# Rows of the second expert table gathered two half rounds behind the first, instead of four

## The diff under test

The lag of `v` behind `u` becomes two rounds. The step at which query products begin to be woven in, which was tied to the lag, stays at 4. Everything that is counted with LAG follows: there are 146 steps in place of 148, and the sum of a finished tile is taken three steps after its last round in place of five.

```diff
 HALF = 4
-LAG = 4
+LAG = 2
+RAMP = 4
@@
 def layer_query(step):
-    return step % 2 == 0 and LAG <= step and step // 2 + 6 < 2 * HEADS
+    return step % 2 == 0 and RAMP <= step and step // 2 + 6 < 2 * HEADS
```

## The program it belongs to

```python
idx, g = peer_retrieve(hf, w_q, sub_keys)        # 8 heads x 16 picks a token
def block(args):
    xb, ib, gb = args
    u = u_emb[ib].astype(jnp.float32)            # gathered rows, 2048 floats each
    act = jnp.einsum("nd,nhkd->nhk", xb.astype(jnp.float32), u)
    wgt = jax.nn.gelu(act, approximate=False) * gb
    v = v_emb[ib].astype(jnp.float32)            # gathered rows again
    return jnp.einsum("nhk,nhkd->nd", wgt, v)
```

## Baseline

| | value |
|---|---|
| time, median of 3 runs | 3820.39 us (3816.16 to 3825.04) |
| profiled execution, time / span | 3814.39 us / 3812.5 us |
| busy: PE / DVE / ACT / POOL | 75% / 63% / 17% / 52% |
| DMA queue of the gathers | 1208.62 MB in 1152 gathers, 75.8% of 16 engines |
| DMA queue of the weights | 196.39 MB, 12.6% |
| mean rate over the span | 369 GB/s |
| in 33 of 40 slices of the span, the DMA share in tenths is | 9 |
| granted TensorE clock, mean | 0.889 |

### One profiled run, no edit

How to read it: one execution, slowest core, us unless ns; L and a number is a source line. 1 busy time by engine, 2 the same in 40 slices (tenths; PEclk the granted TensorE clock), 3 DMA queues, 4 the chain that set the end, 5 groups by cost and what they waited for, 6 DMA issues and landing times.

```text
span 3812.5 us, 29979 instructions
## 1 busy us (share of the span) xinstructions
PE 2853.5 (75%) x10504; PEld 1626.6 (43%) x10504; DVE 2404.7 (63%) x3321; ACT 650.7 (17%) x1569; POOL 1989.6 (52%) x1620
## 2 busy tenths in 40 slices
PE   4555985777666778888987788888877687666667
PEld 2223762333222325666644456664644342222222
DVE  7997057667776556566466676665456666565653
ACT  6663020110000101221010012221010111000000
POOL 5886016655666554434455554345455555555662
PEclk8777997988888999999998999999988899888888
DMA  2002349999999999999999999999999999999998
GB/s 97 14 12 78 134 175 396 419 423 423 421 424 425 427 427 426 422 422 415 425 427 420 427 422 416 423 422 424 427 427 417 420 396 427 427 427 427 427 427 326
DMA packets 197785, 1407.01 MB, mean 369 GB/s; under 512 B 21984, under 2 KB 26336, under 8 KB 26864
## 3 DMA queue, kind: packets, MB, share of 16 engines
q0 software_dynamic: 166064, 1208.62, 75.8%
q1 hardware_dynamic: 31296, 196.39, 12.6%
q10 hardware_dynamic: 288, 0.18, 0.0%
HBM read 1401.86 MB, written 3.24 MB: 369 GB/s over the span
## 4 chain that ended last, share of the span: by engine, by line
DMA 42%; PE 20%; POOL 17%; DVE 13%; issue 6%; ACT 2%; POOLq 0%; DVEq 0%; ACTq 0%
DMA arena<-in_v_dram,arena 27%; DMA arena<-in_u_dram,arena 13%; PE ps L668 12%; PE ps L615 6%; POOL arena L556 6%; POOL arena L545 5%; DMA W<-in_slabs_dram 3%; DVE arena L1438 3%; DVE X L1466 1%; POOL arena L485 1%; POOL arena L487 1%; POOL arena L463 1%; POOL arena L491 1%; PE ps L680 1%; DVE arena L1371 1%
## 5 line engine op out<-in xcount | busy, mean ns | idle before, releaser
L668 PE MATMUL ps<-arena 128*128 128x512 f32 x3584 | 1810.1, 662 | 683.1 <-DMA arena<-in_v_dram,arena 524.9
L1438 DVE CUSTOM_DVE_ANT_0 arena<-arena,HN 128x2048 f32<-128x2048 f32 x576 | 1311.7, 2291 | 1083.6 <-DMA arena<-in_u_dram,arena 1082.8
L556 POOL DMA_INDIRECT arena<-in_v_dram,arena x576 | 870.1, 1511 | 1196.2 <-PE ps L668 847.7
L668 PEld LDWEIGHTS ps<-arena 128*128 128x128 f32 x3584 | 736.7, 213 | 1723.3 <-issue 954.0
L545 POOL DMA_INDIRECT arena<-in_u_dram,arena x576 | 841.0, 1460 | 524.5 <-DVE arena L1431 183.3
L615 PE MATMUL ps<-HT,W 128*128 128x160 f32 (+2 forms) x3584 | 522.0, 307 | 38.5 <-DMA W<-in_slabs_dram 35.9
L615 PEld LDWEIGHTS ps<-HT,W 128*128 128x128 f32 x3584 | 485.8, 192 | 84.3 <-DMA W<-in_slabs_dram 41.2
L1047 ACT ACTIVATE arena<-arena 128x4 f32<-128x4 f32 x144 | 29.6, 205 | 2079.9 <-DVE arena L1438 2079.7
L1466 DVE SCALAR_TENSOR_TENSOR X<-arena,X 128x2048 f32<-128x2048 f32 x128 | 301.0, 2352 | 63.5 <-DMA arena<-in_v_dram,arena 37.8
L615 PE MATMUL ps<-arena,W 128*128 128x160 f32 (+2 forms) x1440 | 234.4, 325 | 15.9 <-DMA W<-in_slabs_dram 15.9
L615 PEld LDWEIGHTS ps<-arena,W 128*128 128x128 f32 x1440 | 209.7, 193 | 43.9 <-DMA W<-in_slabs_dram 17.8
(11 more groups left out here) (217 smaller groups left out, 1886.5 us busy)
## 6 DMA issues: line engine op xcount, KB each, us to landing
W<-in_slabs_dram SPq DMA_DIRECT2D x168, 1024.0 KB, 10.1
arena<-in_u_dram,arena POOLq DMA_INDIRECT x576, 15.3
arena<-in_v_dram,arena POOLq DMA_INDIRECT x576, 14.3
GB<-in_norms_dram SPq DMA_DIRECT2D x7, 1024.0 KB, 14.2
arena<-in_s_bc_dram SPq DMA_DIRECT2D x32, 128.0 KB, 2.1
X<-in_x_dram SPq DMA_DIRECT2D x3, 1024.0 KB, 7.1
GB<-in_keys_dram SPq DMA_DIRECT2D x2, 1024.0 KB, 10.9
out_y_dram<-HN SPq DMA_DIRECT2D x2, 1024.0 KB, 10.5
```

The costliest lines, as they stand in the source:

```text
L556: pool.indirect_dma_start(ring[:, HALF + r, :], None, experts_v[n // LAYER_ROUNDS], bass.IndirectOffsetOnAxis(ap=GI[:, at:at + 1], axis=0) ...
L668: mm = nc.tensor.matmul(ps[:, ACC_BANK + c, :], diag[:, slot, :], ring[:, HALF + r, BANK * c:BANK * (c + 1)], start=first and r == 0, stop ...
L1438: V.tensor_tensor_reduce(ring[:, r, :], ring[:, r, :], HN[:, tile_of(n), :], 1.0, 0.0, ALU.mult, ALU.add, A8[:, n % TURN, r:r + 1]).then_i ...
```

## A guess before measuring

The prediction took the DMA engines as the bound and summed 3820.4 us, less 4.4 for the ends, plus 3 for late weights, to about 3819 us; it predicted 3818 us, within 3803 to 3833.

## Measured

Change in run time: +0.57%.

| | before | with the change |
|---|---|---|
| time, median | 3819.37 us (6 runs) | 3841.86 us (6 runs, 3835.36 to 3844.36) |
| ratio, with its 95% interval | | 1.0057 (1.0044 to 1.0070) |
| profiled execution, time / span | 3814.39 / 3812.5 us | 3844.36 / 3842.5 us |
| mean rate over the span | 369 GB/s | 366 GB/s |

The change makes the kernel 22.5 us slower.

What follows compares the result with a forecast made beforehand.

Steps and rivals of the forecast that it cites:

- The DMA engines are the bound, and the steady part keeps its rate: Steady part: DMA share 1.01 at 421 and 427 GB/s; no byte or gather removed, so the same rate was expected.
- The ends win 4.4 us: Tail: each v round running alone loses about 2.2 us; two such rounds instead of four save 4.4 us; start counted nothing.
- Diagonals now need weights of the same step: Steady part: diagonals of v, which used weights two steps old, now need those made at the start of the same step.
- Only the eight steps with decays count, at 4 us each: Steps with decays ahead of the weights: TensorE starts about 4 us later; eight such steps give a bound of 32 us.
- GpSimd waits for a dot anyway, so a tenth of the 32 us is paid: Same eight steps: GpSimd's wait for a dot and rows in flight hide most of the 32 us bound; 3 us counted.
- The other side: Recurrent stretch: TensorE, busy 334.67 of 380 us, passes most of 32 us on; about 3845 us; slower by over 0.2%: 0.23.

## Looking back

### Why the prediction was wrong

The main cause of the slowdown is that the diagonals of v (the matrices by which TensorE weights the rows) were put behind weights that VectorE makes in the same step, behind an add of 2.35 us and, in some steps, behind the decays of the recurrent block or a tile sum. With the lag at two and the weights made one step earlier, right behind the dots, the kernel took 3817.0 us in place of 3841.9 us (ratios to the kernel before 0.9989 and 1.0057). With the lag left at four and only the weights made that late, it took 3833.6 us against 3819.9 us, so a little over half of the loss comes with the late weights alone.

The prediction said 3818 us, within 3803 to 3833; the terms that it added up gave 3819. Point by point:

- *The DMA engines are the bound, and the steady part keeps its rate.* Right: 19.62 us a round in both traces wherever nothing is woven in, 427 GB/s in the late stretch, before and after.
- *The ends win 4.4 us, as two fewer v rounds run alone, at 12.0 us each where the DMA could do 9.8.* Right in kind, and near in size partly by luck. The win was 5.7 us: the changed kernel was 16.1 us later by round 4, where two rounds at 9.8 us would be 19.6, and 21.8 us shorter behind the last gelu, where two rounds at 12.0 us would be 24.0. The rounds that ran alone in the kernel before came 9.8, 13.4, 12.0 and 12.0 us apart.
- *Diagonals now need weights of the same step.* Right, and it was the point that mattered: ScalarE's wait for weights is 405.6 us, TensorE's wait for diagonals went from 140.2 to 397.1 us.
- *Only the eight steps with decays count, at 4 us each.* This step failed. The dependence exists in all steps, and the add of the step before stands in front of the weights as well. Moving the weights ahead of the tile sums, norm scaling and decays gave back some 11 us (3831.1 us, ratio 1.0032); moving them ahead of the adds too gave back the rest (3817.7 us, ratio 0.9999). Rounds 4 to 35, where there is no decay at all, lost 10.7 us in the trace of the change, 10.0 with the weights ahead of the decays and 3.7 with them ahead of the adds; the stretch of the first recurrent block (rounds 46 to 64) lost 9.5, 2.0 and nothing. (Such a stretch scatters: lag four with early weights, as fast as the kernel before, differs from it by up to 3.6 us.)
- *GpSimd waits for a dot anyway, so a tenth of the 32 us is paid.* This step failed too; it is the term of the sum that was mis-sized, 3 us for what measured 25 us (3841.9 less 3817.0). With 25 in place of 3 the prediction's own sum gives 3841 us. A wait for a dot can hide that TensorE starts late, but not that its first row ends late, and it is the end that frees the v slot. In one step of the changed kernel's trace, GpSimd issued a u gather at 1096.32 us and could issue the v gather behind it only at 1101.14 us, after 2.08 us of waiting for TensorE; with the weights ahead of the add, the same two gathers followed each other with the usual gap of 0.30 us. GpSimd works in order, so a late v slot also holds back the u gathers behind it, and the DMA rate falls, to 297 GB/s over 6.1 us there. Against 427 GB/s that is 1.9 us of transfer, and the round took 21.54 us where it had taken 19.57.
- *The other side: in the recurrent stretch TensorE cannot catch up, about 3845 us.* This rival came within 3.1 us of the measured time, in part by luck. The delay did reach the v slots and the DMA, and the stretch with the first recurrent block fell from 421 to 410 GB/s. But 10.7 us were lost before any recurrent block, and in that block TensorE was not short of time: its busy share fell from 88% to 85%, as it waited more.

The Trainium skill says who waits in "DMA: Bandwidth & Descriptors", section "Anatomy of one DMA — SWDGE (gpsimd) path": DMA engines do not wait on semaphores, the issuing sequencer does, before it dispatches. The traces agree: it is GpSimd's own row that shows the 2.08 us of waiting.

A late start also meets a lower clock, because TensorE has stood idle. After 12.8 us without work its first 6.5 us ran at a granted clock of 0.56, close to the lower of its two levels (1.2 GHz of 2.4); in the 6.1 us after that it had 1.00. The Trainium skill says in "TensorE: Matmul & The Clock Gate", section "What's actually happening", that the throttled clock is the default and that activity releases it; this stretch agrees. The lower clock alone does not make the loss: in the same step the kernel before had 0.73 over 9.7 us, after 6.55 us without work, and the one with the weights ahead of the add had 0.66 over 6.2 us, after 10.89 us, and in both the gather behind did not wait. How much the clock adds was not measured by itself.

Not settled: the late weights cost 25 us with lag two, but 14 us with lag four, at waits for the diagonals of 397 and 431 us. Why the shorter lag makes the same wait dearer was not tried, so nearly half of the loss has late weights as a necessary part but not as its only one. A small loss belongs to the shorter lag whatever the weights do: from the gelu of round 74 to that of round 75, all five kernels with lag two or three take 22.6 to 22.7 us, the three with lag four 20.1 to 20.2 us. Lag two with early weights was 15.9 us slower than the kernel before from round 4 to 95 in its profiled execution, while the ends won 4.7 us; but that execution was 7 us above its kernel's median and that of the kernel before 5 us below its own, so most of the 15.9 us may be scatter.

### What to carry to other kernels

When a lag between two streams is shortened, list for every engine what the consumer needs and where in program order that is made; a value that used to be a step old may now stand behind an add, a reduction or a wait of the same step. Then look at what the in-order issuer of the gathers waits for: a late start of the consumer cost little here as long as the slot was free by the time the issuer came to it, and showed in the time where it was not. Here small work with distant users (four weights, 0.2 us) belongs ahead of large work without them (an add of 2.35 us): with that move, or with one more round of lag, the loss was gone. What the shorter lag is worth by itself stays within the noise: the ratios to the kernel before were 0.9989 at lag two with early weights and 0.9991 at lag three, and 0.9993 at lag four with early weights.

### What the runs showed of the hardware

- 124 us more of TensorE waiting for its diagonals, with the weights ahead of the adds but behind the choices, cost nothing that could be measured against the kernel before (0.9999, 0.9990 to 1.0008), while 257 us more cost 0.57%. A total of waits did not tell the loss; the step followed in the traces shows it in what GpSimd waited for between two gathers.
- In a tail that has v gathers alone, four slots did not fill the DMA engines: the rate was 343 GB/s from 3760 to 3780 us in the kernel before, against 427 GB/s with both kinds of gather in flight. GpSimd waited 2.0 to 2.7 us for TensorE before five of its last seven gathers.

The window of the kernel before in which only v gathers are left (columns length, busy us of PE, PEld, DVE, ACT and POOL, PEclk, DMA share, GB/s):

```profile
3760.00:3780.00 20.00, 19.30 (x46) 8.17 (x45) 4.70 (x3) 2.01 (x5) 7.58 (x8) 1.00 0.93 343
```
